# A two-layer encoder on one core: 64 instead of 32 tokens fetched by index, and two thirds of the expert blocks multiplied in full fp32

## The chip, the core and the metric

The kernel runs on one core of a Trainium2 chip. The metric is device time in microseconds, the median of three runs. Engine names are those of the profile: PE is TensorE (PEld its weight load), DVE is VectorE, ACT is ScalarE, POOL is GpSimd, SP is SyncE, whose only task here is to issue the loads.

## The reference, cut to what matters

Two layers run on 256 tokens of width 1024. Layer 0 mixes tokens by a causal convolution module, layer 1 by latent attention. After each comes PEER, a channel mixer with 16,384 experts; every token chooses 16 experts in each of 8 heads by product keys, and gets a gate for each of these 128 choices. All is float32.

```python
def peer(x, w_q, sub_keys, u, v):
    q = (xt @ w_q).reshape(T, PEER_HEADS, 2, PEER_D_QUERY // 2)
    s = jnp.einsum('thpd,pnd->thpn', q, sub_keys)
    ...                                   # two rounds of top 16: experts, gates (T, 128)
    ub = jnp.take(u, eb, axis=0)          # (tokens, 128, 1024)
    a = jax.nn.gelu(jnp.einsum('td,tkd->tk', xb, ub), approximate=False) * gb
    vb = jnp.take(v, eb, axis=0)
    return jnp.einsum('tk,tkd->td', a, vb)
```

Each sub-layer ends with `x <- LayerNorm(alpha * x + f(x))`.

## The kernel before

**Dense tokens and side tokens.** Fetching 128 rows of u and v for each token would move far more bytes than the two tables hold, so most tokens take the dense way: the table u of a layer is 128 blocks of 128 experts (512 KB each), and PE multiplies every block with the first `DT` = 224 tokens; the gates, which are zero nearly everywhere, are spread over all experts and multiplied in; then PE multiplies every block of v with the result `hid`. The last `SIDE` = 32 tokens take the other way. Their chosen rows are fetched by POOL with indirect DMAs of 128 rows (512 KB) each: 32 tokens fill a quarter of the partitions, so 4 groups sit side by side and `SIDE_ROWS` = 32 gathers cover the 128 choices, for u and again for v. DVE takes a dot product per gathered u tile (`side_dot`, L1798), and a weighted running sum per v tile (`side_weighted`, L1812); a selector matrix brings the sum back to PE (`add_sides`).

**fp32 from three products.** A streamed block lands in one of `RAW` = 4 raw slots. ACT rounds it to fp32r, the fast format (`make_high`, L1126), and DVE or POOL subtracts to get the rest (`make_low`, L542). Three fp32r products, high with high, high with low, low with high, then give nearly full fp32. The activations are split the same way into `xT_high` and `xT_low` (in v: `a_hi`, L1392, and `a_lo`, L1772). High and low blocks live in a ring of `RING` = 3 and in spare rooms of the big tile (`FAR`).

**The u stage.** Blocks 0 to 38 (`EARLY` = 39) are projected by `project_block` (L678, three products of 224 columns for each of 8 chunks of the contraction) while DVE chooses the experts in `select`, with some `make_low` of the stream put between its steps (`TOP_LOWS`, `PICK_LOWS`); POOL makes the other lows of that time. After block `CHOSEN_AT` = 37 PE waits for the choice and turns it. The other blocks run in 44 pairs (`project_merged`): the high block meets both halves of xT in one product of 448 columns (L636), the low block meets `xT_high` in one of 224 (L639). For a pair ACT copies the cross half out of PSUM (`copy_cross`), DVE adds it (`add_cross`, L1707), ACT applies gelu, DVE multiplies with the gates already placed (`late`). In 28 of the pairs PE also spreads the gates of one batch of 8 tokens (`spread`, L1062, 16 products), from one-hot matrices that DVE builds, and DVE gates all earlier blocks of that batch (`gate`).

**The v stage.** 120 blocks go through `combine_columns` (products of 448 and 224 columns, L755 and L760, for each of 8 chunks of the output), 8 more through `combine_tail`. All gathers of u and of v fall into this stage but for the first three, which wait in the buffers (`SIDE_BUFS` = 3).

**Order.** SP issues the loads of the whole program in one order; it may reuse a raw slot when the high and the low of the block before in that slot are made. Every engine runs its own written-out list. DVE's list in the v stage interleaves lows, `a_lo`, `side_dot` and `side_weighted` by block number (`SIDE_DOTS_AT`, `SIDE_SUMS_AT`).

Of the kernel before, what the change touches and what calls it, by code (L numbers as in the profile page):

```python
# [11 lines left out]
ALU = mybir.AluOpType  # L12
# [47 lines left out]
EARLY = 39  # L60
PAIRS = (NKEYS - 1 - EARLY) // 2
CHOSEN_AT = 37
EXP_AT = 28
PICK_LOWS = (31, 37)
TOP_LOWS = {3 * _i: 2 + 4 * _i for _i in range(1, 8)}
# [3 lines left out]
SIDE = 32  # L69
DT = T - SIDE  # L70
SIDE_AT = P - SIDE
SIDE_GROUPS = P // SIDE
SIDE_ROWS = PH * TOPK // SIDE_GROUPS
SIDE_BUFS = 3
SIDE_DOTS_AT = {2 + _d * 7 // 4: _d for _d in range(SIDE_ROWS)}
SIDE_GELU_AT = 58
SIDE_SUMS_AT = {60 + _d * 7 // 4: _d for _d in range(SIDE_ROWS)}
BATCHES = DT // BATCH
DENSE = 8
PAIR_OF = [_b if _b < DENSE else DENSE + (_b - DENSE) * 7 // 4 for _b in range(BATCHES)]  # L80
BATCH_OF = {_pair: _b for _b, _pair in enumerate(PAIR_OF)}
GATE_SCALE = 2.0 ** 15
assert EARLY + 2 * PAIRS == NKEYS - 1 and PAIR_OF[-1] < PAIRS

# [5 lines left out]
WEIGHTS_AT = (107, 111, 115)  # L90


# [4 lines left out]
for _name, _n in STREAM:  # L97
    FIRST[_name], BLOCKS[_name] = _g, _n
    _g += _n

# [27 lines left out]
TAIL = 8  # L128
TURN_AFTER = (4, 2)
COLUMNS = NKEYS - TAIL  # L130
FIRST_COLUMNS, LAST_COLUMNS = 2, 3
Y_CHUNKS = 4
GROW_FROM, GROW_EVERY = 71, 8
# [13 lines left out]
U_FAR, U_FAR_FROM = (40, 48, 56), 9  # L147
for _layer in range(DEPTH):
    for _i in range(U_FAR_FROM, EARLY):
        _k = (_i - U_FAR_FROM) % (len(U_FAR) + RING)  # L150
        if _k < len(U_FAR):
            far(f"u{_layer}", _i, U_FAR[_k])
V_FAR = (0, 8, 16, 24, 32, 40, 48, 56)
V_FAR_LATE = 64
for _layer in range(DEPTH):
    for _i in range(GROW_FROM, NKEYS + (LEAD["mla_in"] if _layer == 0 else 0)):
        _k = (_i - GROW_FROM) % (len(V_FAR) + RING)
        if _k < len(V_FAR):
            far(f"v{_layer}", _i, V_FAR[_k])
# [10 lines left out]
USED_BEFORE = {}  # L170
_last = {}
for _c in range(_g):
    _home = ("far", FAR[_c]) if _c in FAR else _c % RING
    if _home in _last and (_c not in FAR or _last[_home] >= _c - 2 * (len(V_FAR) + RING)):
        USED_BEFORE[_c] = _last[_home] + 1
    _last[_home] = _c

# [23 lines left out]
def last_high_u(n):  # L201

    if n < PICK_LOWS[0] - RING:
        return n + RING + min(n // 6, RING)
    return n + RING + (2 if n < 30 else 1 if n < 35 else 0)


# [5 lines left out]
def pair_banks(pair):  # L213

    first = bank_of(EARLY + 2 * pair)
    return slice(first, first + 2)

# [6 lines left out]
def program(nc, x_rows, x_cols, positions, conv_par, diag, mla_par, ln_par, keys, w_uq, w_uk, w_uv,  # L224
            u_rows, blocks, out):
    with ExitStack() as ctx:
# [9 lines left out]
        far_homes = nc.alloc_sbuf_tensor_at("far_homes", [P, NKEYS, T], F32R, offset=big_at)  # L236
        raw = sb("raw", [P, RAW, D])
# [17 lines left out]
        yT = sb("yT", [P, KD, DT])  # L255
# [11 lines left out]
        side_x = room(112, D)  # L267
        side_sum = side_x
        side_rows = [room(116 + 4 * n, D) for n in range(SIDE_BUFS)]
        own_picks = room(127, 2 * P).rearrange("p (s k) -> p s k", s=2)  # L270
        pick_ids = picks[:, 0, :].bitcast(I32)
        selector = cross[:, 0, 0:P]
# [69 lines left out]
        landed = [sem(f"block_landed_{s}") for s in range(RAW)]  # L342
        high_made = sem("high_made")
        low_made = [sem(f"low_made_{s}") for s in range(RAW)]
# [53 lines left out]
        xT_free = sem("xT_slots_free")  # L398
# [48 lines left out]

        def high_at(c):
            if c in FAR:
                return far_homes[:, FAR[c]:FAR[c] + 4, :].rearrange("p b t -> p (b t)")  # L450
            return high[:, c % RING, :]

        def low_at(c):
            if c in FAR:
                return far_homes[:, FAR[c] + 4:FAR[c] + 8, :].rearrange("p b t -> p (b t)")
            return low[:, c % RING, :]
# [41 lines left out]
        def _(sp):  # L498
            def load(name, c):
                slot = c % RAW  # L500
# [3 lines left out]
                sp.dma_start(raw[:, slot, :], src[c - FIRST[name]]).then_inc(landed[slot], 16)  # L504
# [17 lines left out]
            for name, _ in STREAM:  # L522
                for c in range(max(FIRST[name], RING), end_of[name]):

                    if c >= RAW:
                        sp.wait_ge(high_made, c - RAW + 1)
                        sp.wait_ge(low_made[c % RAW], c // RAW)
# [10 lines left out]
        def make_low(eng, ops, c):  # L538

            slot = c % RAW  # L540
            eng.wait_ge(high_made, c + 1)
            ops.tensor_tensor(low_at(c), raw[:, slot, :], high_at(c).bitcast(F32),  # L542
                              ALU.subtract).then_inc(low_made[slot], 1)

        @block.gpsimd
        def _(pool):
# [32 lines left out]
            for layer in range(DEPTH):  # L579
                u0 = FIRST[f"u{layer}"]  # L580
                pool.wait_ge(block_used, end_of[f"wq{layer}"])
                nc.gpsimd.memset(xT[:, :, :, DT:T].bitcast(F32), 0.0).then_inc(side_zero, 1)
                for n in range(RING, PICK_LOWS[0]):
                    if n not in TOP_LOWS.values():
                        make_low(pool, nc.gpsimd, u0 + n)
                pool.wait_ge(own_picked, layer + 1)
                for g in range(SIDE_GROUPS):
                    at = slice(SIDE * g, SIDE * (g + 1))
                    nc.gpsimd.dma_start(picks[at], own_picks[SIDE_AT:P, :, SIDE_ROWS * g:SIDE_ROWS * (g + 1)]
                                        ).then_inc(picks_in, 16)  # L590
                    nc.gpsimd.dma_start(side_x[at], x[SIDE_AT:P, 1, :]).then_inc(side_x_in, 16)
# [26 lines left out]
        def _(pe):  # L618
            def wait_low(c):

                pe.wait_ge(low_made[c % RAW], c // RAW + 1)

            def project_merged(layer, pair):
# [3 lines left out]
                for c in (c0, c0 + 1):  # L627
# [3 lines left out]
                    bank = bank_of(c - first)  # L631
                    both = work[:, bank, 0:2 * DT].rearrange("p (s t) -> p s t", s=2)
# [10 lines left out]
            def project_block(name, c, splits=None, release=False):  # L643
# [17 lines left out]
                else:  # L661
                    out_ = work[:, c % RING, 0:T]
                    full = first + LEAD.get(name, 0)
                    if c >= full + RING:
                        pe.wait_ge(emptied, c - RING + 1 - full + PROJECTED[name])
                w_high, w_low = high_at(c), low_at(c)
                for k in range(KD):
# [13 lines left out]
                    if release and k == RING - 1:  # L681
                        mm.then_inc(xT_free, 1)
# [80 lines left out]
            def combine_columns(c, slot, chunks, start):  # L763

                for k in chunks:
# [1479 lines left out]
```

## Time and profile before

| | before |
|---|---|
| median of three runs | 1717.34 us (1716.94 to 1717.4) |
| the profiled execution, its time / its span | 1716.15 us / 1714.3 us |
| PE busy / PEld busy | 99% / 92% of the span |
| DVE / ACT / POOL busy | 85% / 54% / 27% |
| mean granted TensorE clock | 0.998 |
| DMA moved | 392.28 MB, 229 GB/s over the span |
| gathers | 128 of 512 KB (64 of u, 64 of v) |

The profiled execution takes 1.85 us more than its span, and is 1.2 us below the median. Matmuls are pipelined, so a single record is longer than the time from one start to the next; the latter is what a stream of them costs. A full fp32 product appears as two records (the 62 products of L867 as 124). The DMA share is the mean busy share of 16 DMA engines, each packet counted from its start to its end.

### The profile page before, as it was taken

What the parts mean: (1) busy time and instruction counts of PE and PEld (TensorE: products, weight loads), DVE (VectorE), ACT (ScalarE), POOL (GpSimd) and SP (SyncE); (2) the same over time, 40 slices, a digit from 0 to 9 for tenths busy, and PEclk for the clock granted to TensorE, in tenths of its full rate; (3) what the DMA queues carried; (4) which work ended last, traced back from release to release, by engine and by line L of the source; (5) the groups of instructions that cost most, each with busy time, mean ns of one, the idle gap of its engine ahead of it and who ended that gap; (6) DMA issues with size and microseconds to landing.
All of it is one profiled execution on the core that took longest, in us unless ns stands there. A gap on an engine that the chain in (4) does not pass through costs nothing.

```text
span 1714.3 us, 30335 instructions
## 1 busy us (share of the span) xinstructions
PE 1689.3 (99%) x11590; PEld 1584.9 (92%) x11590; DVE 1456.4 (85%) x2651; ACT 923.7 (54%) x1497; POOL 459.5 (27%) x262
## 2 busy tenths in 40 slices
PE   8999999999999999999999999999999999999998
PEld 8888999999999999999888899999999999999996
DVE  6984899989998998889756669999899888888995
ACT  5554554656555555555535455456555555555552
POOL 6730651000001443444003018210000034434530
PEclk9999999999999999999999999999999999999999
DMA  7545556555557899899723246475555588888991
GB/s 252 191 138 185 174 183 224 183 185 185 191 190 259 312 329 340 309 328 363 284 103 123 89 158 222 157 237 175 191 189 185 196 303 327 331 315 319 346 333 48
DMA packets 108497, 392.28 MB, mean 229 GB/s; under 512 B 12353, under 2 KB 12993, under 8 KB 108097
## 3 DMA queue, kind: packets, MB, share of 16 engines
q1 hardware_dynamic: 85248, 307.42, 52.3%
q0 software_dynamic: 19072, 68.23, 10.5%
q10 hardware_dynamic: 4032, 14.68, 2.5%
q8 instruction: 93, 1.52, 0.4%
q14 instruction: 52, 0.42, 0.1%
HBM read 388.12 MB, written 1.05 MB: 227 GB/s over the span
## 4 chain that ended last, share of the span: by engine, by line
PE 76%; DVE 15%; DMA 4%; issue 2%; ACT 1%; SPq 0%; DVEq 0%; ACTq 0%
PE work L636 17%; PE y L755 9%; PE work L639 9%; PE work L755 9%; PE work L678 6%; PE work L760 5%; PE y L760 5%; PE y L746 4%; DMA raw<-v 4%; DVE y L1898 3%; PE y L1062 3%; PE work L696 3%; PE y L724 2%; DVE far_homes L542 2%; PE work L699 1%
## 5 line engine op out<-in xcount | busy, mean ns | idle before, releaser
L542 DVE TENSOR_TENSOR low<-raw,high 128x1024 fp32r<-128x1024 f32 x404 | 497.2, 1233 | 72.2 <-ACT high L1126 68.8
L1126 ACT ACTIVATE high<-raw 128x1024 fp32r<-128x1024 f32 x442 | 464.6, 1052 | 165.8 <-PE work L678 70.6
L636 PE MATMUL work<-xT,high 128*128 128x448 f32 x1408 | 321.7, 370 | 0.9 <-DVE low L542 0.9
L599 POOL DMA_INDIRECT big<-u_rows,picks x64 | 117.5, 1837 | 663.1 <-DVE big L1798 649.3
L636 PEld LDWEIGHTS work<-xT,high 128*128 128x128 f32 x1408 | 251.6, 189 | 18.4 <-DVE low L542 1.2
L1392 ACT ACTIVATE xT<-big 128x224 fp32r<-128x224 f32 x256 | 97.6, 387 | 214.7 <-PE work L760 213.4
L639 PEld LDWEIGHTS work<-xT,low 128*128 128x128 f32 x1408 | 184.0, 191 | 5.5
L678 PE MATMUL work<-xT,high 128*128 128x224 f32 (+1 forms) x1056 | 182.5, 277 | 3.9 <-POOL low L542 2.1
L1126 ACT ACTIVATE far_homes<-raw 128x1024 fp32r<-128x1024 f32 x138 | 144.8, 1055 | 74.4 <-DMA raw<-v 36.3
L639 PE MATMUL work<-xT,low 128*128 128x224 f32 x1408 | 184.0, 273 | 0.0
L599 POOL DMA_INDIRECT big<-v,picks x64 | 133.2, 2082 | 160.2 <-DVE big L1812 131.1
L755 PE MATMUL y<-xT,high 128*128 128x448 f32 x664 | 164.8, 370 | 1.7 <-DVE xT L1772 1.7
L678 PEld LDWEIGHTS work<-xT,high 128*128 128x128 f32 x1056 | 161.1, 192 | 5.6 <-POOL low L542 2.3
L755 PE MATMUL work<-xT,high 128*128 128x448 f32 x664 | 162.0, 366 | 0.0
L542 DVE TENSOR_TENSOR far_homes<-raw,far_homes 128x1024 fp32r<-128x1024 f32 x105 | 130.2, 1244 | 22.9 <-ACT far_homes L1126 22.7
L678 PE MATMUL work<-xT,low 128*128 128x224 f32 (+1 forms) x528 | 145.9, 276 | 0.0
L755 PEld LDWEIGHTS work<-xT,high 128*128 128x128 f32 x664 | 124.3, 188 | 10.3
L755 PEld LDWEIGHTS y<-xT,high 128*128 128x128 f32 x664 | 112.9, 190 | 7.9 <-DVE low L542 2.0
L1772 DVE TENSOR_TENSOR xT<-big,xT 128x224 fp32r<-128x224 f32 x256 | 97.5, 386 | 18.0 <-ACT xT L1392 17.5
L1382 ACT ACTIVATE cross<-work 128x448 f32<-128x448 f32 x88 | 47.9, 544 | 116.9 <-PE work L639 116.9
L760 PEld LDWEIGHTS y<-xT,low 128*128 128x128 f32 x664 | 99.4, 190 | 5.2
L542 POOL TENSOR_TENSOR low<-raw,high 128x1024 fp32r<-128x1024 f32 x38 | 91.8, 2428 | 43.0 <-ACT high L1126 43.0
(243 smaller groups left out, 2942.9 us busy)
## 6 DMA issues: line engine op xcount, KB each, us to landing
raw<-u SPq DMA_DIRECT2D x256, 512.0 KB, 3.3
raw<-v SPq DMA_DIRECT2D x256, 512.0 KB, 5.4
raw<-wq SPq DMA_DIRECT2D x32, 512.0 KB, 3.2
raw<-conv_in SPq DMA_DIRECT2D x14, 512.0 KB, 4.2
aux<-ln_par ACTq DMA_DIRECT2D x9, 512.0 KB, 5.5
raw<-conv_out SPq DMA_DIRECT2D x8, 512.0 KB, 3.3
raw<-mla_out SPq DMA_DIRECT2D x8, 512.0 KB, 4.4
big<-diag ACTq DMA_DIRECT2D x6, 512.0 KB, 4.4
```

The costliest lines, as they stand in the source:

```text
L542: ops.tensor_tensor(low_at(c), raw[:, slot, :], high_at(c).bitcast(F32), ALU.subtract).then_inc(low_made[slot], 1)
L599: nc.gpsimd.indirect_dma_start(out=side_rows[before % SIDE_BUFS], out_offset=None, in_=rows, in_offset=bass.IndirectOffsetOnAxis(ap=pick_i ...
L636: nc.tensor.matmul(both, w_high[:, cols], xT[:, k, :, 0:DT], start=(k == 0), stop=False)
L639: mm = nc.tensor.matmul(both[:, 0, :], w_low[:, cols], xT_high[:, k, 0:DT], start=False, stop=(k == KD - 1))
L678: mm = nc.tensor.matmul(out_, w[:, cols], m[:, k, 0:tokens], start=(k == 0 and n == 0), stop=(k == KD - 1 and n == 2))
L696: nc.tensor.matmul(both, w_high[:, cols], xT[:, k], start=(k == 0), stop=False)
L746: mm = nc.tensor.matmul(y[:, 2 * h + m, :], a[:, a_slot, rows], v[:, m * 512:(m + 1) * 512], start=(start and n == 0), stop=(stop and n == 2))
L755: nc.tensor.matmul(columns_bank(k), high_at(c)[:, k * P:(k + 1) * P], xT[:, slot, :, 0:DT], start=start, stop=False)
L760: return nc.tensor.matmul(columns_bank(k)[:, 0, :], low_at(c)[:, k * P:(k + 1) * P], xT_high[:, slot, 0:DT], start=False, stop=stop)
L1126: A(high_at(c), raw[:, slot, :], ACT.Copy).then_inc(high_made, 1)
L1392: A(xT_high[:, (c - v0) % KD, 0:DT], hid[:, c - v0, :], ACT.Copy).then_inc(a_high, 1)
L1772: V.tensor_tensor(xT_low[:, n % KD, 0:DT], hid[:, n, :], xT_high[:, n % KD, 0:DT].bitcast(F32), ALU.subtract).then_inc(a_low, 1)
```

## The change

Twice as many tokens are fetched by index: 64 tokens, in 2 groups, so 64 gathers of u and 64 of v per layer in place of 32 and 32; `DT` falls from 224 to 192, and there are 24 batches in place of 28. A set `FULL` of blocks gets no high and no low: PE multiplies the raw slot itself, as fp32, with fp32 activations, and the slot is given back when PE has used the block. `FULL` holds, in each layer, u blocks 0 to 36 (`EARLY` is now 37) and 127, every second pair of the late ones (22 of 45), and 46 v blocks (those with n % 5 in (1, 3) from 3 to 116). For u, POOL adds `xT_high` and `xT_low` into `x_full` once per layer; for v, `hid` serves as it is. Full pairs have no cross half, so no `copy_cross` and no `add_cross`. DVE's `select` and POOL no longer make lows of early blocks. Two more raw slots lie in the big tile during u blocks 4 to 36, and from u block 43 to v block 111. Of the 64 dot products, 26 move into full pairs of the u stage; 38 stay in the v stage, with all 64 weighted sums. There are five gather buffers. `CHOSEN_AT` is 34; the exponent on ACT (`EXP_AT`) moves from early block 28 to 24. The loads of three attention weights move to the end of the v stage.

```diff
-EARLY = 39
+EARLY = 37
-CHOSEN_AT = 37
-EXP_AT = 28
-PICK_LOWS = (31, 37)
-TOP_LOWS = {3 * _i: 2 + 4 * _i for _i in range(1, 8)}
+CHOSEN_AT = 34
+EXP_AT = 24
-SIDE = 32
+SETS = ((64, 2),)
+SIDE = sum(_n for _n, _ in SETS)
-SIDE_BUFS = 3
-SIDE_DOTS_AT = {2 + _d * 7 // 4: _d for _d in range(SIDE_ROWS)}
-SIDE_GELU_AT = 58
-SIDE_SUMS_AT = {60 + _d * 7 // 4: _d for _d in range(SIDE_ROWS)}
+SIDE_BUFS = 5
+PAIR_OF = [_b * (PAIRS - 3) // (BATCHES - 1) for _b in range(BATCHES)]
+FULL_PAIRS = range(1, PAIRS, 2)
+EARLY_DOTS = 26
+    DOT_PAIRS.setdefault(7 + 2 * (_d * 18 // EARLY_DOTS), []).append(_d)
+SIDE_DOTS_AT = {2 + _d * 11 // 10: EARLY_DOTS + _d for _d in range(V_DOTS)}
+SIDE_GELU_AT = max(SIDE_DOTS_AT) + 3
+SIDE_STEP = (115 - SIDE_GELU_AT - 2) / SIDE_ROWS
+SIDE_SUMS_AT = {SIDE_GELU_AT + 2 + int(_d * SIDE_STEP): _d for _d in range(SIDE_ROWS)}
...
+def whole(layer, n):
+    late = n - EARLY
+    return n < EARLY or n == NKEYS - 1 or late // 2 in FULL_PAIRS
+FULL_V = [_n for _n in range(FIRST_COLUMNS, COLUMNS - LAST_COLUMNS) if _n % 5 in (1, 3)]
...
+EXTRA_EARLY, EXTRA_LATE = (64, 68), (120, 124)
+EXTRA_FROM, EXTRA_LATE_FROM, EXTRA_TO = 4, EARLY + 6, 112
...
-                    if c >= RAW:
-                        sp.wait_ge(high_made, c - RAW + 1)
-                        sp.wait_ge(low_made[c % RAW], c // RAW)
+                    if c in BEFORE:
+                        before = BEFORE[c]
+                        if before in FULL:
+                            sp.wait_ge(block_used, before + 1)
+                        else:
+                            sp.wait_ge(high_made, HIGHS[before])
+                            sp.wait_ge(low_made[RAW_SLOT[before]], LOWS[before])
+                    if name[0] == "u" and c == FIRST[name] + EXTRA_FROM:
+                        sp.wait_ge(block_used, FIRST[name])
+                    if name[0] == "u" and c == FIRST[name] + EXTRA_LATE_FROM:
+                        sp.wait_ge(picks_in, 16 * SIDE_GROUPS * (int(name[1]) + 1))
...
+                nc.gpsimd.tensor_tensor(x_full[:], xT_high[:, :, 0:DT].bitcast(F32), xT_low[:, :, 0:DT].bitcast(F32),
+                                        ALU.add).then_inc(x_full_ok, 1)
...
-                for n in range(RING, PICK_LOWS[0]):
-                    if n not in TOP_LOWS.values():
-                        make_low(pool, nc.gpsimd, u0 + n)
...
+            def whole_products(c, out_):
+                for k in range(KD):
+                    mm = nc.tensor.matmul(out_, raw_at(c)[:, k * P:(k + 1) * P], x_full[:, k, :],
+                                          start=(k == 0), stop=(k == KD - 1))
+                mm.then_inc(block_used, 1)
...
+                if c in FULL:
+                    n = c - FIRST["v0" if c < FIRST["mla_in"] else "v1"]
+                    for k in chunks:
+                        mm = nc.tensor.matmul(columns_bank(k)[:, 0, :], raw_at(c)[:, k * P:(k + 1) * P], hid[:, n, :],
+                                              start=False, stop=False)
+                    return mm
...
+                pe.wait_ge(x_full_ok, layer + 1)
                 project(f"u{layer}", 0, 1)
...
-                    add_cross(layer, pair)
+                    if pair not in FULL_PAIRS:
+                        add_cross(layer, pair)
                     ...
                     make_low(dve, V, u0 + n + 4)
                     if b is not None:
                         gate(layer, b)
+                    for d in DOT_PAIRS.get(pair, ()):
+                        side_dot(layer, d)
                     late(layer, pair)
...
-                    if layer == 0 and c - v0 in WEIGHTS_AT:
-                        mla_weights(WEIGHTS_AT.index(c - v0))
...
                 if layer + 1 < DEPTH:
+                    for n in range(3):
+                        mla_weights(n)
```

`make_low`, `make_high`, `a_hi` and `a_lo` return at once for a block of `FULL`; `wait_low` then waits for the raw slot's landing.

## Rows read from the trace of the kernel before

**Rows 1.** Windows: us, busy PE, PEld, DVE, ACT, POOL (instructions), clock, DMA share, GB/s.

```profile
164.90:280.00 115.10, 113.63 (x1008) 112.66 (x1007) 104.76 (x438) 59.92 (x90) 57.43 (x30) 1.00 0.54 177
280.00:529.50 249.50, 249.07 (x1858) 236.98 (x1857) 229.59 (x287) 146.30 (x244) 3.76 (x3) 1.00 0.58 195
529.50:842.00 312.50, 308.72 (x1948) 292.55 (x1948) 271.12 (x380) 172.97 (x264) 120.47 (x61) 0.99 0.90 325
...
1371.30:1679.60 308.30, 306.25 (x1945) 290.53 (x1945) 265.63 (x360) 170.31 (x259) 122.63 (x61) 1.00 0.88 320
```

**Rows 2.** Timeline of PE, early u blocks: start, us, engine, line, operation, count.

```profile
196.18 8.20 PE L678 MATMUL work<-xT,far_homes 128*128 128x224 f32 x72
204.22 0.39 PE L678 MATMUL work<-xT,high 128*128 128x224 f32 x2
```

**Rows 3.** Timeline of PE, one late pair, its spread, the next pair's start.

```profile
292.74 1.88 PE L636 MATMUL work<-xT,high 128*128 128x448 f32 x8
...
297.86 1.07 PE L1062 MATMUL y<-aux 128*128 128x128 f16 x16
298.74 1.88 PE L636 MATMUL work<-xT,high 128*128 128x448 f32 x8
```

**Rows 4.** Timeline of PE, v blocks: one block, and the start 14 blocks on.

```profile
601.60 0.99 PE L755 MATMUL y<-xT,high 128*128 128x448 f32 x4
...
603.24 0.60 PE L760 MATMUL y<-xT,low 128*128 128x224 f32 x4
...
604.13 0.99 PE L755 MATMUL y<-xT,high 128*128 128x448 f32 x4
...
636.93 0.99 PE L755 MATMUL y<-xT,high 128*128 128x448 f32 x4
```

**Rows 5.** Timeline of PE, query projection: 8 products of 512 columns, and what follows.

```profile
142.58 2.00 PE L696 MATMUL work<-xT,high 128*128 128x512 f32 x8
144.42 1.12 PE L699 MATMUL work<-xT,low 128*128 128x256 f32 x8
```

**Rows 6.** Timeline of PE, full fp32 products of 256 columns, and what follows.

```profile
56.90 22.62 PE L867 MATMUL y<-big 128*128 128x256 f32 x104
79.36 1.26 PE L853 MATMUL work<-ident,big 128*128 128x128 f32 x10
```

**Rows 7.** Timeline of PE, full fp32 products of 128 columns (scores), and what follows.

```profile
167.60 7.32 PE L1035 MATMUL y<-big 128*128 128x128 f32 x64
174.67 0.46 PE L678 MATMUL work<-xT,high 128*128 128x224 f32 x2
```

**Rows 8.** Timeline of DVE, the last step of the choice in layer 0.

```profile
272.35 0.42 DVE L1661 TENSOR_TENSOR aux<-big 128x256 f32<-128x256 f32 x1
```

**Rows 9.** Groups of DVE instructions by line, 530 to 830 us: busy, mean ns.

```profile
L542 DVE TENSOR_TENSOR low<-raw,high 128x1024 fp32r<-128x1024 f32 x82 | 100.0, 1221 | 15.4 <-ACT high L1126 15.2
...
L1772 DVE TENSOR_TENSOR xT<-big,xT 128x224 fp32r<-128x224 f32 x118 | 45.4, 386 | 8.2 <-ACT xT L1392 8.0
L1812 DVE SCALAR_TENSOR_TENSOR big<-big,side_hid 128x1024 f32<-128x1024 f32 x31 | 39.6, 1277 | 0.0
L1798 DVE SCALAR_TENSOR_TENSOR big<-big 128x1024 f32<-128x1024 f32 x32 | 39.0, 1218 | 0.0
```

**Rows 10.** Windows of 20 us in the v stage of either layer (columns as rows 1).

```profile
800.00:820.00 20.00, 20.00 (x129) 19.01 (x128) 17.30 (x22) 11.81 (x17) 5.13 (x5) 1.00 1.01 392
...
1620.00:1640.00 20.00, 20.00 (x129) 18.99 (x128) 19.12 (x23) 12.34 (x18) 9.45 (x5) 1.00 1.00 372
```

**Rows 11.** A window of 4 us with loads and hardly a gather (columns as rows 1).

```profile
808.00:812.00 4.00, 4.00 (x28) 3.83 (x28) 4.00 (x6) 2.72 (x4) 0.94 (x1) 1.00 1.02 415
```

**Rows 12.** DMA of the v stage, 540 to 820 us: queues (packets, MB, share), landing.

```profile
q1 hardware_dynamic: 16368, 59.58, 60.7%
q0 software_dynamic: 8777, 31.97, 29.7%
...
raw<-v SPq DMA_DIRECT2D x115, 512.0 KB, 5.8
```

## The prediction before the run

> **What bounds the kernel now.** I read the windows by stage first, then PE's timeline inside each stage, then the DVE groups, and last the DMA windows. In every stage of layer 0 that the change touches PE is the full engine [rows 1]: the early u blocks take 115.1 us with 113.6 busy, the late pairs 249.5 with 249.1, the v stage 312.5 with 308.7. The granted clock is 1.00 there, the upper level. DVE comes next (105, 230 and 271 us). DMA has room in the u stage (share 0.54 to 0.58, 177 to 195 GB/s) and little in the v stage (0.90 and 0.88, 325 and 320 GB/s). So the stages are priced by PE first, and then it is asked whether the other two can feed a faster PE.
>
> **What a product costs PE.** Starts count, not record lengths. A 224-column product takes (204.22 - 196.18) / 72 = 111.7 ns [rows 2]. In the v stage eight of 448 take 1.64 us, 205 each, and eight of 224 take 0.89 us, 111 each; 14 blocks take 35.33 us, 2.523 each [rows 4]. Eight of 512 take 1.84 us, 230 each [rows 5]. A late pair takes 5.12 us (2.56 a block) and a spread 0.88 [rows 3]. A full fp32 product is two records: 216 ns each at 256 columns [rows 6], 110.5 at 128 [rows 7].
>
> No row has the new widths. For full fp32 at 192 columns the straight line between these two gives 163 ns a record, so 16 x 163 = 2.61 us a block; were it nearer to the 216, say 177, a block would take 2.83. I take the line. For fp32r at 384 columns, the line from 448 to 512 gives 180, the line from 224 to 448 gives 168 + 10 = 178; I take 178. At 192 the last line gives 97, but no row of a full-size f32 product is under 110.5, even at 128 columns: 110.5 above, 97 below. I take 110.5, the nearer row. A split block is then 8 x (178 + 110.5) = 2.31 us.
>
> The Trainium skill (TensorE: Matmul & The Clock Gate, LDWEIGHTS) says that a weight load takes its 128 columns over 1.2 GHz, about 107 ns, however little is multiplied with it; by that a split block is 2.28 us and the forecast about 7 us lower. The row at 110.5 ns agrees with such a floor.
>
> **The change on PE, per layer.**
> - Early blocks and the last one: 40 x 8 x 3 x 111.7 ns = 107.2 us become 38 x 2.61 = 99.2. Saved 8.0.
> - Late pairs: 88 x 2.56 = 225.3 become 46 x 2.31 + 44 x 2.61 = 221.1. Saved 4.2.
> - Spreads: 28 x 0.88 become 24 x 0.88. Saved 3.5.
> - v columns: 120 x 2.523 = 302.8 become 74 x 2.31 + 46 x 2.61 = 291.0, a mean of 2.425 us a block. Saved 11.8.
> - The 1.5 us that PE idled in the early u stage [rows 1], waiting for lows that no longer exist. Saved 1.5.
>
> That is 29.0 us a layer, 58.0 in all. Against the profiled execution's own 1716.15 us it gives 1658.2; the median of the runs is 1.2 above that execution, so 1659.4. This is the end at which PE stays the only bound. Most of it comes from fewer columns, not from the fp32 format: in pairs and in v a full block costs 0.30 us more than a split one.
>
> **Moved or added work that I cost at nothing.** The choice ends at 272.8 us in layer 0 [rows 8]. It loses 13 lows of 1.22 us [rows 9], so it ends near 257; PE reaches block 34 at 174.67 + 33 x 2.61 = 260.8 [rows 7], some 4 us later. If the choice came later than that, PE would wait by the difference. `x_full` is made by POOL while PE works through the query projection; POOL, relieved of lows, is free. The new wait of SP for the picks, at u block 43, holds all later loads behind it; the picks follow the choice by one small DMA, and six blocks are then loaded or under way. The attention weights are issued some 30 us later than before, and used only after the first products of the latent projection.
>
> DVE gains and loses. In the late pairs 43 lows go and 26 dots come (1.22 us each): 230 becomes about 209, of 239 that PE takes. In the v stage about 80 lows, 80 `a_lo` (0.386 at most), 38 dots and 64 sums (1.277) make 98 + 31 + 46 + 82 = 257 us, of 291 [rows 9]. That fits, at 88%, as it does today; a dot that waits for its gather, though, holds every low behind it in DVE's list.
>
> **What DMA must deliver.** This is the open cost. In the v stage some 31 of the 128 gathers of a layer are issued before it (26 dots and the five buffers), 97 remain, and they end near block 111. With 111 loads of blocks that is 208 x 0.524 MB = 109 MB in 112 blocks, 0.974 MB a block. At 2.425 us a block PE asks for 402 GB/s; today it is 325. Rows near full share show 392 GB/s (share 1.01) and 372 (1.00) with gathers in them [rows 10], and 415 with hardly one [rows 11]. In both rows of 20 us PE was busy throughout: they show what was delivered, not what could have been at most. So I take the higher, 392: 2.485 us a block, 0.060 x 112 = 6.7 us a layer more, 13.4 in all. Forecast: 1658.2 + 13.4 = 1671.6, and 1.2 for the median: 1673 us. Bounds: at 415 nothing is added (1659); at 372, 2.618 us a block, 43.2 in all, 1703.
>
> **Rivals.**
> 1. PE alone is the bound, 1659 or, with the narrow product at 97 ns (0.108 us off 120 split blocks a layer, 26 in all), 1633. For it: the 415, and five gather buffers and six raw slots that let transfers run ahead. Against it: 402 GB/s would have to flow for 270 us on end.
> 2. DMA binds harder, 1687 to 1713. A full block's raw slot comes free only when PE has used it, so the load six blocks on is issued with five blocks (12.1 us) left for landing (5.8 us median [rows 12], and longer at more load), high, low and DVE's list. At the packet times of today the loads (59.58 MB in 0.607 of 280 us, 350 GB/s) and the gathers (31.97 MB in 0.297, 384 GB/s) would take 166 + 133 = 299 us, 2.668 a block: 54 us in all, 1714, no change to speak of. Against it: packets overlap, since 415 was reached at a share of 1.02.
> 3. Slower: with gathers in the mix, the engines give no more than the loads' packets give today, 350 GB/s [rows 12]. Then a block takes 2.783 us, 40.1 us a layer: 1658.2 + 80.2 = 1738, 1740 for the median. It decides from about 360 GB/s down. Against it: the 392 and the 372. The Trainium skill (DMA: Bandwidth & Descriptors, Specifications) puts a core's limit of HBM at about 358 GB/s, half a stack; by it the time would be 1726. The rows above it disagree, with one core running.
> 4. The full product costs more than the line says. At 177 ns a record, 128 full blocks a layer are 0.22 us dearer each, 56 us in all, and the change gives almost nothing. The two rows at 128 and 256 leave little room for it.
>
> **How the numbers follow.** Forecast near 1673 (1663 to 1687): 0.45. Rival 1 (under 1663): 0.26. Rival 2 as a smaller gain (1687 to 1713): 0.15; no change by rivals 2 or 4: 0.04; slower by rival 3 or by stalls on top of rival 2: 0.10. A measurement here tells apart 0.2%, 3.4 us. So faster 0.86, same 0.04, slower 0.10. For the range I leave out the slower and unchanged cases, the end of rival 2 above 1708, and what lies under 1648: some 0.18 together. 1648 to 1708.
>
> **What would show it.** Right: early u blocks 2.61 us apart, full pairs 5.22, split pairs 4.62 plus spread; PE still above 97% in the u stage; in the v stage gaps of PE, released by DVE lows or by landings, at 380 to 400 GB/s and a share near 1. Rival 1 would show a v stage with no gaps; rivals 2 and 3 a rate that stays under 375 at full share and v blocks of 2.6 us or more. Wrong in a way that I have no price for: PE waiting for the choice at block 34, or `late` behind the dots holding up the banks of the pairs.

## The result and the profile after

The change made the kernel faster, but by little: the median went from 1717.4 to 1710.75 us, a ratio of 0.9948 [0.9931, 0.9966] (this ratio, like those below, is taken over all runs and so is not the quotient of the two medians). The prediction said 1673 and 1648 to 1708. The profiled execution of the kernel after took 1710.75 us, its span is 1708.9 us (1714.3 before), and its mean granted clock is 0.985 (0.998 before). The gain in the span is 5.4 us where 58.0 less 13.4 were forecast. Full in fp32 are 82 of the 128 u blocks of a layer and 46 of its 128 v blocks: half of all blocks, and not two thirds of them as the title has it.

The span cut at the stages, from one first product to the next, shows where the rest went:

| stretch, us | before | after |
|---|---|---|
| up to u of layer 0 | 164.92 | 164.73 |
| u, layer 0 | 367.32 | 349.60 |
| columns of v, layer 0 | 309.42 | 319.47 |
| tail of v, attention, query of layer 1 | 164.84 | 169.07 |
| u, layer 1 | 367.32 | 349.57 |
| columns of v, layer 1 | 305.67 | 321.08 |
| end | 34.81 | 35.38 |

The u stages gave 17.7 us each, 0.5 more than forecast. The v stages, which should have given 11.8 us before any DMA cost, lost 10 and 15. The windows of the kernel after, by stage (early u, late u and v of layer 0, then v of layer 1; columns as in [rows 1]):

```profile
164.70:268.60 103.90, 103.90 (x664) 103.88 (x663) 78.32 (x417) 23.25 (x51) 8.19 (x10) 1.00 0.63 209
268.60:508.00 239.40, 239.25 (x1799) 238.28 (x1799) 184.51 (x263) 84.84 (x178) 33.58 (x26) 1.00 0.74 257
508.00:842.00 334.00, 313.19 (x2001) 308.44 (x2001) 254.59 (x339) 117.24 (x181) 146.20 (x97) 0.97 0.93 358
1350.00:1675.00 325.00, 304.48 (x1944) 300.60 (x1944) 240.15 (x309) 109.36 (x169) 144.63 (x97) 0.96 0.93 361
```

In u, PE is busy for nearly all of the time. In v it is idle for some 20 us of either layer and the clock is 0.97 and 0.96, though neither DVE (254.6 of 334) nor DMA (share 0.93) is full on average. The average hides two different parts. First the long window over the middle of layer 0's v stage, then windows of 20 us, one from its middle and those from 740 to 820 us (the columns end at 833.8):

```profile
520.00:760.00 240.00, 238.84 (x1569) 236.64 (x1567) 197.27 (x263) 82.50 (x123) 130.25 (x87) 1.00 1.02 401
560.00:580.00 20.00, 19.98 (x132) 19.53 (x131) 17.67 (x30) 5.90 (x9) 11.06 (x7) 1.00 1.03 409
740.00:760.00 20.00, 19.61 (x129) 19.01 (x127) 15.66 (x17) 6.55 (x10) 11.34 (x8) 1.00 1.03 408
760.00:780.00 20.00, 17.44 (x115) 17.13 (x115) 15.32 (x16) 7.77 (x11) 9.96 (x7) 1.00 1.01 399
780.00:800.00 20.00, 16.22 (x98) 16.09 (x97) 9.41 (x11) 2.63 (x5) 5.99 (x4) 0.91 0.75 261
800.00:820.00 20.00, 12.06 (x62) 11.49 (x60) 10.40 (x11) 5.13 (x8) 0.00 (x0) 0.79 0.43 148
```

For 240 us PE is busy 99.5% of the time while DMA moves 401 GB/s, more than the 392 of [rows 10]. Then PE falls to 81% and 60%, DVE to about half, the DMA share to 0.75 and 0.43. At the end of the stage nothing is full: everybody waits for somebody.

PE's own waits there are four. In its timeline (start, length, and in brackets the idle time before and what released it) they stand before blocks 104 (the expectations below call it 105), 110, 114 and 117; blocks 117 to 119 are worked together, chunk by chunk of the output:

```profile
772.16 0.95 PE L850 MATMUL y<-xT,far_homes 128*128 128x384 f32 x4 [2.56 <-DVE xT L1878]
...
790.55 1.06 PE L850 MATMUL y<-xT,far_homes 128*128 128x384 f32 x4 [3.78 <-DVE xT L1878]
791.41 1.48 PE L850 MATMUL work<-xT,far_homes 128*128 128x384 f32 x4
...
797.82 0.85 PE L850 MATMUL work<-xT,far_homes 128*128 128x384 f32 x4
...
806.35 1.62 PE L850 MATMUL y<-xT,far_homes 128*128 128x384 f32 x4 [4.18 <-DVE xT L1878]
...
825.28 0.98 PE L850 MATMUL y<-xT,high 128*128 128x384 f32 x2 [9.04 <-DVE xT L1878]
```

They add up to 19.6 us (layer 1: 2.52, 4.22, 4.03 and 9.07, 19.8 us). The waits of PE for `a_lo` over the v stage of layer 0, in the kernel before and in the kernel after (total, times, longest):

```profile
PE y L755 <- DVE xT L1772: 3.8, 3, 2.0
PE y L850 <- DVE xT L1878: 19.8, 5, 9.0
```

All four gaps are released by `a_lo` (L1878), the split of PE's own activations, an operation of 0.35 us. The second gap, followed back through ACT's and DVE's timelines, shows why so small a step comes late:

```profile
779.65 0.36 ACT L1492 ACTIVATE xT<-big 128x192 fp32r<-128x192 f32 x1 [0.88 <-PE work L863]
786.63 1.06 ACT L1231 ACTIVATE far_homes<-raw 128x1024 fp32r<-128x1024 f32 x1 [6.62 <-DMA raw<-v]
787.59 0.35 ACT L1492 ACTIVATE xT<-big 128x192 fp32r<-128x192 f32 x1
```

```profile
787.72 1.22 DVE L617 TENSOR_TENSOR far_homes<-raw,far_homes 128x1024 fp32r<-128x1024 f32 x1 [4.88 <-ACT far_homes L1231]
788.86 1.28 DVE L1907 SCALAR_TENSOR_TENSOR big<-big,side_hid 128x1024 f32<-128x1024 f32 x1
790.06 0.35 DVE L1878 TENSOR_TENSOR xT<-big,xT 128x192 fp32r<-128x192 f32 x1
```

When PE has used block 106, a full block, ACT makes the `a_hi` of block 109 and then goes for the next high in its list, that of block 112. Block 112 goes into the slot that block 106 has just given up, so its load was issued in that same moment, and ACT stands 6.62 us for the landing. The `a_hi` of block 110 (787.59), whose input has long been there, stands in ACT's list behind it; DVE's list holds a low and a sum before the `a_lo` (790.06); PE starts at 790.55.

The reach of ACT's list and the number of slots meet there. `last_high` lets ACT run ahead by `RING` = 3 blocks plus one more for every 8 (`GROW_EVERY`) from block 82 on: 6 blocks at 106, 7 at 114. There are six slots up to block 111 and four from 112 on (`EXTRA_TO`). By the kernel's own slot table, blocks 112, 115, 117 and 120 wait for the use of blocks 106, 111, 113 and 116. All four blocks waited for are full ones. ACT wants the high of 115 right after PE's block 109: it then waits for a landing that waits for PE to use block 111, and the `a_hi` of block 114 stands in its list behind that wait. Block 104 is another case: its `a_hi` stands behind the highs of blocks 104 and 105, and ACT waits 3.76 and 1.55 us for their landings while the DMA is full; their slots come from blocks 98 and 99, which PE had used before.

After each of the three longer gaps the rows show PE's lower clock: four 384-column products take 1.48 us at 791.41 and 0.85 at 797.82, and the two at 825.28 take 0.98. The granted clock (the third number from the end) just behind the third gap:

```profile
806.00:810.00 4.00, 3.65 (x13) 3.68 (x14) 3.04 (x5) 3.37 (x4) 0.00 (x0) 0.50 0.46 175
```

### The profile page after: what moved, and what is told of

Read it like the earlier page. It is cut to its first block, busy times and chain, and to the rows that moved or that the text cites. A ratio compares the mean times of both kernels' runs of the same rounds, so it can differ in the third digit from the quotient of the medians.

```text
span 1708.9 us, 27780 instructions
## 1 busy us (share of the span) xinstructions
PE 1650.9 (97%) x10822; PEld 1593.7 (93%) x10822; DVE 1270.0 (74%) x2459; ACT 602.8 (35%) x1099; POOL 476.9 (28%) x342
## 3 DMA queue, kind: packets, MB, share of 16 engines
HBM read 455.23 MB, written 1.05 MB: 267 GB/s over the span
## 4 chain that ended last, share of the span: by engine, by line
PE 82%; DVE 9%; DMA 6%; ACT 2%; issue 2%; SPq 0%; DVEq 0%; ACTq 0%
PE work L710 25%; PE work L730 7%; PE y L863 6%; PE y L850 6%; PE work L863 6%; PE work L850 5%; DMA raw<-v 5%; PE work L733 4%; PE y L841 3%; DVE y L1993 3%; PE work L855 3%; PE y L855 3%; PE work L791 3%; PE y L1165 3%; PE y L819 2%
## 5 line engine op out<-in xcount | busy, mean ns | idle before, releaser
L710 PE MATMUL work<-columns,raw 128*128 128x192 f32 x2624 | 436.8, 327 | 0.0
L710 PEld LDWEIGHTS work<-columns,raw 128*128 128x128 f32 x2624 | 425.2, 190 | 0.0
L617 DVE TENSOR_TENSOR low<-raw,high 128x1024 fp32r<-128x1024 f32 x238 | 297.4, 1251 | 133.0 <-ACT high L1231 124.4
L1231 ACT ACTIVATE high<-raw 128x1024 fp32r<-128x1024 f32 x254 | 266.9, 1053 | 133.5 <-DMA raw<-v 83.8
L1907 DVE SCALAR_TENSOR_TENSOR big<-big,side_hid 128x1024 f32<-128x1024 f32 x126 | 161.2, 1279 | 5.8 <-DMA big<-v,picks 2.3
L1825 DVE SCALAR_TENSOR_TENSOR big<-big 128x1024 f32<-128x1024 f32 x128 | 152.7, 1217 | 0.4 <-DMA big<-u_rows,picks 0.3
L730 PE MATMUL work<-xT,high 128*128 128x384 f32 x736 | 150.4, 345 | 0.0
L863 PE MATMUL y<-big,raw 128*128 128x192 f32 x736 | 136.9, 329 | 0.0
L863 PE MATMUL work<-big,raw 128*128 128x192 f32 x736 | 134.7, 326 | 0.0
L730 PEld LDWEIGHTS work<-xT,high 128*128 128x128 f32 x736 | 126.3, 189 | 0.0
L850 PE MATMUL work<-xT,high 128*128 128x384 f32 x456 | 98.5, 335 | 0.0
```

The source lines that it names most:

```text
L617: ops.tensor_tensor(low_at(c), raw_at(c), high_at(c).bitcast(F32), ALU.subtract).then_inc(low_made[RAW_SLOT[c]], 1)
L710: mm = nc.tensor.matmul(out_, raw_at(c)[:, k * P:(k + 1) * P], x_full[:, k, :], start=(k == 0), stop=(k == KD - 1))
L730: nc.tensor.matmul(both, w_high[:, cols], xT[:, k, :, 0:DT], start=(k == 0), stop=False)
L850: nc.tensor.matmul(columns_bank(k), high_at(c)[:, k * P:(k + 1) * P], xT[:, slot, :, 0:DT], start=start, stop=False)
L863: mm = nc.tensor.matmul(columns_bank(k)[:, 0, :], raw_at(c)[:, k * P:(k + 1) * P], hid[:, n, :], start=False, stop=False)
L1231: A(high_at(c), raw_at(c), ACT.Copy).then_inc(high_made, 1)
```

## Theories and experiments

Theory A: the time is lost to order at the end of the v stage, by ACT's growing lead against slots that come free only when PE has used a full block. The rival, theory B: the DMA can't bring what a faster PE asks for, loads and gathers together, and the gaps are late landings for want of rate. The table has all runs; the times of the columns of v are from each run's profile, ratios are to the kernel before.

| run | ratio [95%] | median, us | columns of v, layers 0 / 1, us |
|---|---|---|---|
| kernel after | 0.9948 [0.9931, 0.9966] | 1710.75 | 319.47 / 321.08 |
| six slots to the end | 0.9818 [0.9783, 0.9852] | 1690.73 | 313.54 / 311.11 |
| no full v block from 100 on | 0.9750 [0.9710, 0.9789] | 1677.99 | 305.46 / 303.20 |
| splits six blocks ahead | 0.9721 [0.9686, 0.9755] | 1674.17 | 301.74 / 300.89 |
| half of the sum gathers | 0.9827 [0.9790, 0.9864] | 1692.58 | 313.75 / 312.08 |
| splits ahead, six slots | 0.9652 [0.9636, 0.9668] | 1660.71 | 297.14 / 297.65 |
| splits ahead, no full from 100 | 0.9715 [0.9690, 0.9741] | 1672.00 | 301.30 / 299.49 |
| all three | 0.9692 [0.9673, 0.9711] | 1667.85 | 300.73 / 300.43 |
| no full v block at all | 0.9824 [0.9792, 0.9857] | 1689.21 | 314.21 / 302.88 |
| no grown lead | 0.9786 [0.9768, 0.9805] | 1681.78 | 302.78 / 302.46 |
| four slots from block 80 | 1.0133 [1.0109, 1.0157] | 1743.62 | 339.62 / 337.74 |

**Six slots to the end.** The two extra slots stay until the v stage is over.

```diff
-EXTRA_FROM, EXTRA_LATE_FROM, EXTRA_TO = 4, EARLY + 6, 112
+EXTRA_FROM, EXTRA_LATE_FROM, EXTRA_TO = 4, EARLY + 6, 128
```

> Edit: the two extra raw slots stay to v block 127 instead of 111. Two theories of the time lost in the last 17 v blocks of a layer (in the changed kernel PE waits there in four gaps of 2.6, 3.8, 4.2 and 9.0 us, 19.6 us in layer 0, and runs the products after them at the lower clock). Theory A: slots and order. A full block gives its raw slot back only after PE has used it; ScalarE waits in order for the landing of a block whose load waits for such a slot, and the activation splits of nearer blocks stand behind it. With six slots to the end the gaps at blocks 114 and 117 (13.2 us a layer) shrink by half or more, those at 105 and 110 stay: 13 to 24 us less than the changed kernel, 1687 to 1698. Theory B: the gaps are the debt of a saturated DMA. Then slots change nothing: within 5 us of 1710.

A third of the gaps of layer 0 went, as theory A has it: 13.4 of 19.6 us are left. PE's timeline of this run, before blocks 104, 110, 115 and 117:

```profile
772.43 0.95 PE L850 MATMUL y<-xT,far_homes 128*128 128x384 f32 x4 [2.55 <-DVE xT L1878]
...
792.81 1.62 PE L850 MATMUL y<-xT,far_homes 128*128 128x384 f32 x4 [4.18 <-DVE xT L1878]
...
807.70 0.94 PE L850 MATMUL y<-xT,high 128*128 128x384 f32 x4 [0.38 <-DVE xT L1878]
...
819.15 0.98 PE L850 MATMUL y<-xT,high 128*128 128x384 f32 x2 [6.33 <-DVE xT L1878]
```

The gap before block 114, of 4.18 us in the kernel after, is gone but for 0.38 us before block 115, and the last one shrank by 2.7: block 115 now waits for 109 and not for 111. The gap before block 110 stays, since 112 waits for 106 with six slots too: a lead of 6 against 6 slots.

**No full v block from 100 on.** The last blocks are split again, so their slots come free when ACT and DVE have read them.

```diff
-FULL_V = [_n for _n in range(FIRST_COLUMNS, COLUMNS - LAST_COLUMNS) if _n % 5 in (1, 3)]
+FULL_V = [_n for _n in range(FIRST_COLUMNS, 100) if _n % 5 in (1, 3)]
```

> Edit: no full v block from 100 on (6 blocks of a layer are split in three products as before; their slots come free when the low is made). Theory A: all four gaps go, 19.6 us a layer and 3 to 4 us of lower clock, and six blocks cost PE 0.3 us less each: 40 to 50 us less, 1661 to 1671. Theory B: the same bytes move, so at most the 3.6 us of the six cheaper blocks: 1705 to 1710.

Seven full blocks fewer per layer (101 to 116; the expectation counted six) take 14 and 18 us off the columns of v, where PE's own saving on seven blocks would be some 2 us. That is theory A, with less gain than it expected: gaps of 2.30, 1.23 and 2.91 us stay in layer 0, still released by `a_lo`.

**Splits six blocks ahead.** Nothing is changed in slots, blocks or bytes; `a_hi` and `a_lo` are made six blocks ahead in place of three, so that PE's activations no longer stand behind the wait for a landing.

```diff
+A_AHEAD = 6
...
-        blocks = range(n + RING, n + RING + 1)
+        blocks = range(n + A_AHEAD, n + A_AHEAD + 1)
...
-        blocks = range(n + RING, n + KD)
+        blocks = range(n + A_AHEAD, n + KD)
...
-                for c in range(v0 + 1, v0 + RING):
+                for c in range(v0 + 1, v0 + A_AHEAD):
...
-                for n in range(1, RING):
+                for n in range(1, A_AHEAD):
```

> Edit: ScalarE and VectorE split the activations of v six blocks ahead of PE instead of three (xT has eight slots), so that they no longer stand behind the late landings. Theory A: the landings themselves come as late as before but PE needs them later; the gaps shrink to what the highs and lows of the late blocks cost, half or less: 20 to 40 us less, 1670 to 1690. Theory B: within 5 us of 1710.

This is the cleanest test of order, since it moves only order, and it gives 18 and 20 us back. Of the gaps released by the split none is left, the one before block 104 included. One of 5.10 us stays before the last three column blocks (117 to 119), with another releaser, the low of a block itself (PE's waits over the whole run: total, times, longest):

```profile
PE y L851 <- DVE far_homes L618: 9.4, 2, 5.1
```

**Half of the sum gathers.** Theory B's test: every second gather of v rows is replaced by a copy of a few bytes; the contribution of those rows is left out.

```diff
+                    if n >= SIDE_ROWS and n % 2 == 1:
+                        nc.gpsimd.dma_start(side_rows[before % SIDE_BUFS][:, 0:4], x[:, 1, 0:4]
+                                            ).then_inc(side_in[before % SIDE_BUFS], 16)
+                        return
```

> Edit: every second gather of v rows is left out (a few bytes are copied in its place, so those rows' contribution is wrong): 16.8 MB a layer less to move in the second half of the v stage. Theory A: the gaps at the end stay, since neither slots nor order change; only the slower pace before them (2.45 us a block against 2.42) is won back and the landings are 1 to 3 us earlier: 3 to 15 us less, 1695 to 1708. Theory B: the debt is gone and with it the gaps: 35 us or more less, under 1675.

The rate over the middle of the stage fell from 401 to 353 GB/s, but three of the four gaps of layer 0 stayed:

```profile
520.00:760.00 240.00, 239.31 (x1585) 239.14 (x1585) 200.82 (x265) 83.31 (x125) 107.70 (x87) 1.00 0.94 353
```

```profile
785.87 0.95 PE L854 MATMUL y<-xT,far_homes 128*128 128x384 f32 x4 [3.12 <-DVE xT L1882]
...
801.50 1.62 PE L854 MATMUL y<-xT,far_homes 128*128 128x384 f32 x4 [3.99 <-DVE xT L1882]
...
821.12 0.98 PE L854 MATMUL y<-xT,high 128*128 128x384 f32 x2 [9.55 <-DVE xT L1882]
```

So theory B is not the cause of these three. It has a part of its own, though: the first gap, before block 104, is not there any more (in layer 1, 0.75 of its 2.52 us are left, and the second gap there fell from 4.22 to 2.52). It is the one that falls in a window at share 1.01. The gain is a bit more than theory A's upper end.

**Splits ahead and six slots.** The edits of the first and the third run together.

```diff
+A_AHEAD = 6
...
-EXTRA_FROM, EXTRA_LATE_FROM, EXTRA_TO = 4, EARLY + 6, 112
+EXTRA_FROM, EXTRA_LATE_FROM, EXTRA_TO = 4, EARLY + 6, 128
...
-        blocks = range(n + RING, n + RING + 1)
+        blocks = range(n + A_AHEAD, n + A_AHEAD + 1)
...
```

> Edits of both: splits of the activations six blocks ahead, six raw slots to v block 127. With the splits ahead PE still waited 5.1 us in layer 0 and about as long in layer 1, for the low of one of the last three column blocks. Theory A (slots and order): six slots bring that landing earlier, so most of these 10 us go: 5 to 10 us less than with the splits ahead alone, a ratio to the kernel before of 0.966 to 0.969. Theory B (what is left is DMA debt): no change, 0.971 to 0.973.

This is the best version, a little better than theory A had it (0.966 to 0.969), and faster than both kernels. Its window over the v columns, and all waits of its PE for the stream of v in the run:

```profile
514.30:800.00 285.70, 284.92 (x1873) 282.80 (x1873) 234.07 (x307) 100.78 (x151) 145.16 (x97) 1.00 1.01 397
```

```profile
PE y L851 <- DVE far_homes L618: 5.6, 3, 2.9
PE y L851 <- DVE low L618: 0.6, 2, 0.4
```

PE is busy 99.7% of 285.7 us with DMA at 397 GB/s, the clock is 1.00, and the waits of 40.1 us that `a_lo` released in the kernel after are gone.

**Splits ahead, no full v block from 100 on; and all three.** With the splits ahead, is it better to give up the last full blocks, or to add that to the slots?

```diff
+A_AHEAD = 6
...
-FULL_V = [_n for _n in range(FIRST_COLUMNS, COLUMNS - LAST_COLUMNS) if _n % 5 in (1, 3)]
+FULL_V = [_n for _n in range(FIRST_COLUMNS, 100) if _n % 5 in (1, 3)]
...
```

> Edits of both: splits six blocks ahead, no full v block from 100 on. Theory A: the slots of the last blocks come free when their lows are made, and six blocks of a layer cost PE 0.3 us less: 6 to 14 us less than with the splits ahead alone, ratio 0.964 to 0.969. A rival: the six more highs and lows of a layer load VectorE at the end, where its sums stand too, and take the gain back: 0.970 to 0.975.

```diff
+A_AHEAD = 6
...
-FULL_V = [_n for _n in range(FIRST_COLUMNS, COLUMNS - LAST_COLUMNS) if _n % 5 in (1, 3)]
+FULL_V = [_n for _n in range(FIRST_COLUMNS, 100) if _n % 5 in (1, 3)]
...
-EXTRA_FROM, EXTRA_LATE_FROM, EXTRA_TO = 4, EARLY + 6, 112
+EXTRA_FROM, EXTRA_LATE_FROM, EXTRA_TO = 4, EARLY + 6, 128
...
```

> All three edits. Theory A: they remove the same gaps, so together little more than the better pair: ratio 0.963 to 0.968. The floor at which PE alone is the bound was put at 0.9655 of the kernel before, with the six blocks 2 us lower.

Neither: 0.9715 is no clear gain on the 0.9721 of the splits ahead alone, and 0.9692 is worse than the 0.9652 above. Both runs have a wait of some 5.4 us in either layer for a DVE low before block 117, 10.9 us in all, with six slots as with four. In the run with all three edits:

```profile
PE y L851 <- DVE far_homes L618: 10.9, 2, 5.4
```

The likely reason, which no run singles out, is that the seven blocks more that ACT and DVE must split load the end. Full blocks there are not the harm, as long as what PE needs does not queue behind their slots. So the first missed theory A's figure, and its rival, more work to split at the end, held; the second missed its range by a little.

**No full v block at all.**

```diff
-FULL_V = [_n for _n in range(FIRST_COLUMNS, COLUMNS - LAST_COLUMNS) if _n % 5 in (1, 3)]
+FULL_V = []
```

> The changed kernel with no full v block at all: every v block gets its high and its low. PE alone would take 120 x 2.31 = 277 us for the columns of a layer in place of 290, and raw slots come free early, so if PE and slots were all, the gaps go and the time is about 1645 to 1660. But VectorE then has 120 lows, 120 splits, 38 dots and 64 sums, 146 + 42 + 46 + 82 = 316 us a layer: if VectorE's sum decides, the stage takes 318 to 330 us, as long as in the changed kernel or longer, 1707 to 1735.

```profile
515.00:825.00 310.00, 292.65 (x1894) 280.75 (x1893) 301.09 (x412) 163.92 (x251) 195.56 (x97) 0.98 0.98 375
```

DVE is busy for 301 of 310 us (294 of 299 in layer 1): with all blocks split it becomes the bound. The mechanism is the expected one, its size was put too high. Even so this run is faster than the kernel after (0.9824 against 0.9948): there the stall costs more than the full blocks save. It shows what the full blocks are for: a block costs PE 0.3 us more in full fp32, but takes a low of 1.25 us and an `a_lo` off DVE, which 64 fetched tokens load with dots and sums.

**No grown lead.** `last_high` stays at 3 blocks.

```diff
-GROW_FROM, GROW_EVERY = 64 * T // DT - 2, 8
+GROW_FROM, GROW_EVERY = 64 * T // DT - 2, 1000
```

> The changed kernel, but ScalarE's lead in making highs stays at three blocks to the end of v (there it grows from three blocks at block 82 to seven at 119). Theory A says that the gaps come from the grown lead meeting slots that are not free yet, so the gaps at blocks 105, 110 and 114 go (10.5 us a layer), and the one at 117 shrinks; but the eight tail blocks are then split late, in about 8 us that PE must wait. Together 5 to 20 us less than the changed kernel: ratio 0.983 to 0.992, with the gaps moved into the tail. If the slots alone were at fault, whatever the lead, the gaps at 114 and 117 would stay and the time too: 0.993 to 0.998.

The gaps before blocks 104, 110 and 114 are gone, with four slots at the end and every full block in place: lead and slots are the two sides of one cause. It gave more than expected. Its own waits stand later, before block 117 (3.87 us in either layer) and before the first tail block (2.62), for lows not made ahead; over the whole run:

```profile
PE y L850 <- DVE far_homes L617: 8.0, 3, 3.9
PE y L841 <- DVE far_homes L617: 5.4, 3, 2.6
```

**Four slots from block 80.** The counter-test, which makes the suspected cause larger.

```diff
-EXTRA_FROM, EXTRA_LATE_FROM, EXTRA_TO = 4, EARLY + 6, 112
+EXTRA_FROM, EXTRA_LATE_FROM, EXTRA_TO = 4, EARLY + 6, 80
```

> The changed kernel with the two extra slots given up at block 80 instead of 111. Theory A: from there a full block's slot leaves three blocks (7.3 us) for landing, high, low and the lists in front of them, which take 11 to 13 us; with two such slots in five blocks and some six rounds that is 20 to 50 us a layer more: ratio 1.02 to 1.05. Theory B (DMA debt): the bytes are the same, the ratio stays within 0.99 to 1.0.

Slower than the kernel before, by 1.3%. That is the expected direction, but below the expected range of 1.02 to 1.05: the columns of v grew by 20 and 17 us over those of the kernel after, and waits of the same kind add up to 60.8 us in 15 places, where the kernel after has 40.1 us in 10. Over the whole run:

```profile
PE y L850 <- DVE xT L1878: 60.8, 15, 9.7
```

## Why the prediction was off

The sign and PE's terms held; the time came out 38 us above the forecast and just over the range, through a stall that had a place in the text but no price.

**What a full fp32 product costs: right.** Where 2.61 us a block were taken from the line between [rows 6] and [rows 7], 33 blocks of the kernel after take (260.28 - 174.48) / 33 = 2.600:

```profile
174.48 85.97 PE L710 MATMUL work<-columns,raw 128*128 128x192 f32 x528
260.28 0.82 PE L1149 MATMUL y<-ident,aux 128*128 128x128 f32 x6
```

The second row is the turn of the choice. It has no idle time before it, so PE did not wait for the choice at block 34. Rival 4 falls with the first row.

**The split block: right.** Predicted 2.31 us, measured 285.31 - 283.01 = 2.30 in a late pair of 285.31 - 280.64 = 4.67 (predicted 4.62):

```profile
280.64 1.67 PE L730 MATMUL work<-xT,high 128*128 128x384 f32 x8
...
283.01 1.59 PE L730 MATMUL work<-xT,high 128*128 128x384 f32 x8
284.44 1.03 PE L733 MATMUL work<-xT,low 128*128 128x192 f32 x8
285.31 5.39 PE L710 MATMUL work<-columns,raw 128*128 128x192 f32 x32
```

A product of 384 columns takes (284.44 - 283.01) / 8 = 179 ns, where 178 were taken, and one of 192 takes (285.31 - 284.44) / 8 = 109 ns, where the choice was between 110.5 and 97. The end of rival 1 at 1633, which needs the 97, falls.

**The v columns on PE: right.** Five blocks, two of them full, take (533.74 - 521.66) / 5 = 2.416 us each, where 2.425 was predicted; from block 3 to block 101 it is (761.91 - 521.66) / 98 = 2.4515:

```profile
521.66 1.49 PE L863 MATMUL y<-big,raw 128*128 128x192 f32 x8
...
533.74 1.49 PE L863 MATMUL y<-big,raw 128*128 128x192 f32 x8
...
761.91 1.49 PE L863 MATMUL y<-big,raw 128*128 128x192 f32 x8
```

**DMA: the term was about the right size and no rate, and rival 3 is disproved.** The prediction let PE stretch to 2.485 us a block, 6.7 us a layer, because no row showed more than 392 GB/s with gathers. The DMA gave 401 over 240 us. The excess of 2.4515 over 2.416 is 3.5 us in 98 blocks; with half of the sum gathers the same 98 blocks take 2.425 each, so some 2.6 us of it go with the gathers. Adding the gap of 2.56 us before block 104, which went in that run as well, some 5 to 6 us a layer hang on the DMA. They are single stretches and not a slower pace. The gap needs the order of the lists too, since it is also gone with the splits ahead and without the grown lead. The Trainium skill (DMA: Bandwidth & Descriptors, Specifications) puts a core's limit of HBM at about 358 GB/s, the half of a stack that two cores share. With one core running these rows show 401, and the measurement decides.

**The failed step: the end of the v stage.** The prediction multiplied a mean block by 120. Rival 2 named the right fact, that a full block's slot comes free only when PE has used it, but counted "five blocks (12.1 us) left for landing" as the same distance throughout, and priced the harm as DMA load. It overlooked two things in the code: the slots fall to four at block 112, and ACT's lead grows to 7. From where the lead reaches the number of slots, no landing can be early enough. The sum had no term for it. What it cost is 19.6 and 19.8 us of gaps in the two layers, not a rate but three places in a list (and one in which the DMA has a part), and the lower clock behind them. The sign "gaps at 380 to 400 GB/s and a share near 1" fits the first gap alone; in windows cut to the other three, the DMA moved 345, 239 and 291 GB/s:

```profile
769.60:772.16 2.56, 0.01 (x1) 0.03 (x1) 2.56 (x4) 0.20 (x1) 1.91 (x2) 1.00 1.02 395
786.70:790.55 3.85, 0.08 (x1) 0.03 (x1) 2.83 (x4) 1.24 (x2) 0.14 (x1) 1.00 0.88 345
802.20:806.35 4.15, 0.00 (x0) 0.03 (x1) 3.90 (x4) 0.43 (x2) 0.00 (x0) 0.82 0.73 239
816.20:825.28 9.08, 0.04 (x2) 0.03 (x1) 4.27 (x6) 5.18 (x10) 0.00 (x0) 0.63 0.83 291
```

That the time lies within rival 2's 1687 to 1713 is chance: its signs, a rate under 375 at full share and v blocks of 2.6 us or more, did not come (401 and 2.4515).

Against the version with splits ahead and six slots, the span of the kernel after is 1708.9 - 1659.6 = 49.3 us longer. The columns make 45.8 of it: 39.4 of gaps, less the 5.4 (2.5 and 2.9) that the better version still waits there, and some 12 more, nearly all of it from block 103 on, where products at the lower clock follow the gaps. The stretch after the columns of layer 0 makes 169.07 - 165.37 = 3.7: PE is idle for 1.8 us between 850 and 860 us and has a clock of 0.93 in the 20 us behind. This part goes with the slots and not with the gaps: the three versions with six slots to the end take 165.4 us there, all other versions of the changed kernel 167.3 to 171.9. The rest is within 0.2 us.

**Rival 1 is what the change can give.** With PE alone as the bound the prediction had 1659.4 of 1717.34, a ratio of 0.966. The version with splits ahead and six slots measures 0.9652 [0.9636, 0.9668]. In the spans it gains 1714.3 - 1659.6 = 54.7 of the 58.0 us: the u stages gave 1.0 more than forecast, the columns of v 12.3 and 8.0 in place of 11.8 each. So the sum was nearly right as a floor, and it is nearly reached once two parameters of order fit the new release of the slots. That rival had 0.26, too little for what the DMA could do and rightly less than all for a kernel whose lists had not been followed.

**DVE: right.** It fits into the v stage at 254.6 of 334 us. It is no bound as long as the full blocks are there; with no full v block it is.

What stays open: why the mean block is 2.444 us, (761.34 - 521.80) / 98, even in the best version, where PE waits hardly at all. It is not a slower pace: of the 19 stretches of five blocks from block 3 to block 98, 13 take 12.08 us, 2.416 a block, and six take 0.1 to 0.7 us more in that version. With half of the sum gathers 18 of the 19 take 12.08, so the longer ones go with the DMA; through which wait is not shown.

## What to carry to other kernels

When the release of a buffer moves from an early reader to the last consumer, compare the lead of each engine that works in order with the number of buffers left, block by block up to the end of the stage: where the lead reaches it, a small step that the consumer needs queues behind a landing that waits for the consumer. Put the cheap steps that the consumer waits for ahead of the waits for transfers. A mean rate per block prices the middle of a stage; price its end, where rings shrink and leads grow, by itself.

## What the runs showed of the hardware

DMA at a share of 1.02 moved 401 GB/s for 240 us with block loads and indirect gathers mixed, and 408 and 409 in windows of 20 us, with one core running. A gather of 128 rows kept POOL for a mean of 1.33 us (u) and 1.54 us (v), where before it was 1.84 and 2.08, though the DMA was busier. In the run with no full v block, where DVE is busy for 301 of 310 us, it is 1.56 and 2.07. So it rose and fell with DVE's load in these runs; that DVE's load sets it is not shown.

```profile
L680 POOL DMA_INDIRECT big<-u_rows,picks x128 | 169.8, 1327 | 543.9 <-DVE big L1825 523.5
...
L680 POOL DMA_INDIRECT big<-v,picks x128 | 197.4, 1542 | 171.0 <-DVE big L1907 129.3
```

In the kernel after, the gaps of 3.8 to 9.1 us cost PE more than themselves: behind each of them products run at the lower of the two clock levels (1.2 GHz), 1.48 in place of 0.85 us for four of 384 columns, with a granted clock of 0.50 from 806 to 810 us. A gap of 2.56 us in layer 0 left the clock as it was (1.00 from 772 to 778 us), while one of 2.52 us in layer 1 was followed by such a stretch:

```profile
1609.98 1.25 PE L850 MATMUL y<-xT,far_homes 128*128 128x384 f32 x4 [2.52 <-DVE xT L1878]
1611.03 1.48 PE L850 MATMUL work<-xT,far_homes 128*128 128x384 f32 x4
```
